# Attention and output projection of a decoder step: copies ahead of exponentials, the first norm and three weight casts inside the loop

### What does this kernel compute?

```python
z = x @ w_in                                       # 1024 -> 2816 columns and gates
o_A = stick_breaking(q_a, k_a, v_a)                # 8 heads x 64, prompt and samples
o_B = nsa_attend(q_b, compressed, selected, window)   # 8 heads x 64, three branches
m = concat(rms(o_A) * g_A, rms(o_B) * g_B) @ w_out # two norms of 512, then 1024 x 1024
h = LayerNorm(alpha * x + m)
y = LayerNorm(alpha * h + PEER(h))                 # w_q, keys, top-16 routing, 16384 experts
```

### Which lines change?

What is computed stays the same; order, queues and some places in memory change.

- **Loop, ACT:** `np_copy(u)` now stands ahead of `np_exp(u + 2)`. Tiles 0, 1 and 3 of `w_out` are cast in steps 3, 4 and 5. The squares of the first norm are cut in two: those of the prompt's 256 tokens ahead of the loop, those of the 32 sample tokens in step 6; the root of the first norm comes at the start of step 7.
- **Loop, DVE:** `np_scale(1)` stands ahead of the samples' argument, `np_scale(u + 1)` ahead of `np_max(u + 2)`. The copy of the samples' result moves from step 6 to step 5, followed by the rest part of tile 0; the addition of the squares and the rest part of tile 1 come in step 6.
- **Loop, PE:** `ss_tokens` stands ahead of the transposes and values of step 5; `rms_sums(0)` ahead of `ns_turn` in step 7.
- **SP:** the loads of tiles 0, 1 and 3 wait for `ss_tri`, the end of the samples' sums, and no longer for the last of `ss_values`.
- **Output projection:** tile 3 changes its place in the order, its buffer and its PSUM bank with tile 2; `rms_sums(1)` comes after three first halves, and the fourth behind it.
- **LayerNorm and queries:** the casts stand behind the squares, `mean` moves from DVE to ACT, `h_low` comes after all of `stretch`, and the third `w_q` tile takes its eight rest-part matmuls at the end.

The diff, without the two tables of places that go with the change of tiles 2 and 3:

```diff
@@ SP
+            sp.wait_ge(ss_tri, 1)
+            for n in (0, 1, 3):
+                load(AT_OUT + n, w_out[n])
             sp.wait_ge(ss_pv, 2)
-            for n in range(N_OUT):
+            for n in (2, 4, 5, 6, 7):
                 load(AT_OUT + n, w_out[n])
@@ PE, loop
                     np_scores(u + 2)
+                if u == 5:
+                    ss_tokens()
                 if u == 7:
+                    rms_sums(0)
                     ns_turn()
                 if u < 8:
                     np_turn(u)
-                if u == 7:
-                    rms_sums(0)
...
-                if u == 5:
-                    ss_tokens()
@@ PE, output projection and queries
             out_tile(1, range(4))
-            out_tile(2, range(4))
-            pe.wait_ge(np_o, 4)
             out_tile(3, range(4))
             rms_sums(1)
-            for c in range(4):
+            pe.wait_ge(np_o, 4)
+            out_tile(2, range(4))
+            for c in OUT_ORDER[0:4]:
                 out_tile(c, range(4, KD))
...
-                    mm(ps[:, c, 0:T], w_lo[slot][:, block_], h_hi[:, kd, :], start=False, stop=False)
+                    if c < 2:
+                        mm(ps[:, c, 0:T], w_lo[slot][:, block_], h_hi[:, kd, :], start=False, stop=False)
...
+            for kd in range(KD):
+                ins = mm(ps[:, 2, 0:T], w_lo[(AT_Q + 2) % 4][:, kd * 128:(kd + 1) * 128], h_hi[:, kd, :],
+                         start=False, stop=kd == KD - 1)
+            ins.then_inc(w_mm, 2)
@@ ACT
+            act.wait_ge(sb_o, 4)
+            A(sqb[:, 0:4, 0:TP], oT[:, 0:4, 0:TP], ACT.Square)
             act.wait_ge(ss_t, 1)
...
             for u in range(8):
-                if u + 2 < 8:
-                    np_exp(u + 2)
                 if u == 7:
+                    act.wait_ge(rm_mm, 1)
+                    deviation(srow[:, :], ps[:, 7, 0:T], 512).then_inc(rm_sd, 1)
                     act.wait_ge(ns_tb, 1)
...
                 np_copy(u)
+                if u + 2 < 8:
+                    np_exp(u + 2)
                 if u == 0:
                     ss_exp()
                 if u in (2, 3):
                     ns_exp(u - 2)
+                if u == 3:
+                    act.wait_ge(ss_pv, 1)
+                    high_of(AT_OUT)
+                if u == 4:
+                    high_of(AT_OUT + 1)
+                if u == 5:
+                    high_of(AT_OUT + 3)
                 if u == 6:
                     act.wait_ge(ss_o, 1)
-                    A(sqb[:, 0:4, :], oT[:, 0:4, :], ACT.Square).then_inc(rm_sq, 1)
-                    high_of(AT_OUT)
-                    high_of(AT_OUT + 1)
...
+                    A(sqb[:, 0:4, TP:T], oT[:, 0:4, TP:T], ACT.Square).then_inc(rm_sq, 1)
...
-            act.wait_ge(ln_mu, 1)
-            A(mean2[:, :], mean[:, :], ACT.Square).then_inc(ln_mu2, 1)
+            act.wait_ge(ln_mm, 1)
+            A(mean2[:, :], ps[:, 4, 0:T], ACT.Square, scale=1.0 / D).then_inc(ln_mu2, 1)
+            A(mean[:, :], ps[:, 4, 0:T], ACT.Copy, scale=1.0 / D).then_inc(ln_mu, 1)
@@ DVE, loop
             np_scale(0)
+            np_scale(1)
             ss_argument()
             for u in range(8):
...
-                if u == 6:
-                    dve.wait_ge(ss_tok, 1)
-                    V.tensor_copy(oT[:, 0:4, TP:T], ps[:, 7, 0:128].rearrange("p (h t) -> p h t", h=4)).then_inc(ss_o, 1)
+                if u >= 1 and u + 1 < 8:
+                    np_scale(u + 1)
                 if u + 2 < 8:
                     np_max(u + 2)
-                if u + 1 < 8:
-                    np_scale(u + 1)
...
+                if u == 5:
+                    dve.wait_ge(ss_tok, 1)
+                    V.tensor_copy(oT[:, 0:4, TP:T], ps[:, 7, 0:128].rearrange("p (h t) -> p h t", h=4)).then_inc(ss_o, 1)
+                    low_next()
+                if u == 6:
+                    squares_added(0)
+                    low_next()
```

More of the change, by code:

```diff
@@ L381, in trunk @@
         U_ALONE = NE - DT // 8
-        OUT_PLACE = (2, 3, 6, 0, 1, 6, 0, 1)
-        OUT_BANK = (4, 5, 7, 6, 0, 1, 2, 3)
-        OUT_DONE = [2 * AT_OUT + 4 + c + 1 if c < 4 else 2 * (AT_OUT + c + 1) for c in range(N_OUT)]
+        OUT_ORDER = (0, 1, 3, 2, 4, 5, 6, 7)
+        OUT_PLACE = (2, 3, 0, 6, 1, 6, 0, 1)
+        OUT_BANK = (4, 5, 6, 7, 0, 1, 2, 3)
+        OUT_DONE = [2 * AT_OUT + 4 + OUT_ORDER.index(c) + 1 if c < 4 else 2 * (AT_OUT + c + 1) for c in range(N_OUT)]
         def place(n):
@@ L927, in _ @@
                 for c in range(3):
-                    if kd % 4 == 0:
+                    if kd == 0 and c == 2:
+                        pe.wait_ge(part_hi, 2 * (AT_Q + c + 1))
+                    elif kd % 4 == 0 and c < 2:
                         lows = halves(0, AT_Q + c)
@@ L937, in _ @@
                     ins = mm(ps[:, c, 0:T], w_hi[(AT_Q + c) % 4][:, kd * 128:(kd + 1) * 128], h_lo[:, kd, :],
-                             start=False, stop=kd == KD - 1)
-                    if kd == KD - 1:
+                             start=False, stop=c < 2 and kd == KD - 1)
+                    if c < 2 and kd == KD - 1:
                         ins.then_inc(w_mm, 2)
+            lows = halves(0, AT_Q + 2)
+            pe.wait_ge(lows[0], lows[2])
+            for kd in range(KD):
+                ins = mm(ps[:, 2, 0:T], w_lo[(AT_Q + 2) % 4][:, kd * 128:(kd + 1) * 128], h_hi[:, kd, :],
+                         start=False, stop=kd == KD - 1)
+            ins.then_inc(w_mm, 2)
             pe.wait_ge(keys_in, 16)
@@ L1222, in o_high @@
                 nc.scalar.copy(o_hi[:, c, :], oT[:, c, :]).then_inc(o_h, 1)
[L1224 to L1226 removed]
+            for u in range(8):
+                if u == 7:
+                    act.wait_ge(rm_mm, 1)
+                    deviation(srow[:, :], ps[:, 7, 0:T], 512).then_inc(rm_sd, 1)
+                    act.wait_ge(ns_tb, 1)
+                    nc.scalar.copy(ptss[:, :, :], ps[:, 2:4, :])
+                    nc.scalar.copy(ptns[:, :, :], ps[0:32, 0, :].rearrange("p (a b) -> p a b", b=256))
+                    nc.scalar.copy(ptcs[:, :], ps[0:NC_, 1, 0:256]).then_inc(ns_pt, 1)
+                np_copy(u)
+                if u + 2 < 8:
+                    np_exp(u + 2)
+                if u == 0:
+                    ss_exp()
+                if u in (2, 3):
+                    ns_exp(u - 2)
+                if u == 3:
[6 more added lines that the diff above has]
+                if u == 6:
+                    act.wait_ge(ss_o, 1)
+                    A(sqb[:, 0:4, TP:T], oT[:, 0:4, TP:T], ACT.Square).then_inc(rm_sq, 1)
+            for c in range(4):
+                o_high(c)
             act.wait_ge(ns_pv, 1)
             nc.scalar.copy(os_[:, :, :], ps[:, 0:2, 0:128]).then_inc(ns_r, 1)
[L1229 to L1230 removed]
             high_of(AT_OUT + 2)
@@ L1239, in _ @@
                 o_high(c)
-            before = (None, OUT_DONE[2], OUT_DONE[3], OUT_DONE[4], OUT_DONE[0], OUT_DONE[1], OUT_DONE[6], OUT_DONE[7])
-            for c in range(KD):
-                high_of(AT_OUT + 4 + c, before[c])
-                act.wait_ge(m_pre, c + 1)
+            behind = {2: ((5, 3),), 3: ((6, 2),), 4: ((7, 4), (8, 0)), 5: ((9, 1),), 6: ((10, 6),)}
+            for m, c in enumerate(OUT_ORDER):
+                act.wait_ge(m_pre, m + 1)
                 A(sqb[:, c, :], xTs[:, c, :], ACT.Square).then_inc(ln_sq, 1)
-            act.wait_ge(ln_mu, 1)
-            A(mean2[:, :], mean[:, :], ACT.Square).then_inc(ln_mu2, 1)
+                for tile_, free in behind.get(m, ()):
+                    high_of(AT_OUT + tile_, OUT_DONE[free])
+            act.wait_ge(ln_mm, 1)
+            A(mean2[:, :], ps[:, 4, 0:T], ACT.Square, scale=1.0 / D).then_inc(ln_mu2, 1)
+            A(mean[:, :], ps[:, 4, 0:T], ACT.Copy, scale=1.0 / D).then_inc(ln_mu, 1)
             act.wait_ge(ln_sd, 1)
@@ L1627, in _ @@
             ins.then_inc(ns_o, 1)
-            low_next()
+            low(2 * (AT_OUT + 4), (AT_OUT + 2) % 4, place(AT_OUT + 2))
+            lows[0] = AT_OUT + 4
             squares_added(1)
@@ L1704, in _ @@
                     center(c + 2)
-                if c >= 4:
-                    h_low(c - 4)
-            for c in range(4, KD):
+            for c in range(KD):
                 h_low(c)
+                if c == 3:
+                    low_next()
             dve.wait_ge(h_l, KD)
```

38 lines of the change are left out of this document (8 added, 30 removed).

### Where does the old version spend its time?

One profiled execution on the slowest core, in us unless ns is written; L12 is line 12 of the kernel. 1 busy time (PEld: TensorE's weight loads), 2 busy tenths in 40 slices (PEclk: granted clock), 3 DMA queues, 4 the chain that ended last, 5 costly groups with the idle time before them and its releaser, 6 DMA issues.

```text
span 1093.1 us, 23504 instructions
## 1 busy us (share of the span) xinstructions
PE 1057.1 (97%) x7240; PEld 949.1 (87%) x7240; DVE 857.7 (78%) x1949; ACT 553.7 (51%) x1049; POOL 127.0 (12%) x151
## 2 busy tenths in 40 slices
PE   6999999879999999999999999999999999999996
PEld 6997646869999999999999999998788888888875
DVE  4424357688988988888559999978788888888887
ACT  5435456444544444444555555545555555555543
POOL 0244400000001000454000000001110101010100
PEclk9999989989999999999999999999999999999998
DMA  7655903333458766999864444458888888888862
GB/s 258 263 201 183 358 39 136 116 116 136 148 206 281 255 232 227 345 411 414 316 217 140 140 136 139 142 173 288 314 290 292 287 289 290 286 292 285 296 234 92
DMA packets 96248, 253.19 MB, mean 232 GB/s; under 512 B 11424, under 2 KB 44224, under 8 KB 95408
## 3 DMA queue, kind: packets, MB, share of 16 engines
q1 hardware_dynamic: 81840, 196.84, 51.8%
q0 software_dynamic: 14368, 55.87, 14.5%
HBM read 232.60 MB, written 22.12 MB: 233 GB/s over the span
## 4 chain that ended last, share of the span: by engine, by line
PE 85%; DMA 8%; DVE 4%; ACT 2%; issue 1%; SPq 0%; DVEq 0%; ACTq 0%
PE ps L551 13%; PE ps L552 13%; PE ps L553 12%; PE ps L1017 10%; PE ps L1018 10%; PE ps L1019 10%; DMA activations<-u_out 6%; PE ps L990 5%; PE ps L635 1%; DVE w_lo L1385 1%; PE ps L921 1%; DMA a_in<-activations 1%; DMA ring<-in_w_q_dram 1%; PE ps L1004 1%; ACT w_hi L1065 1%
## 5 line engine op out<-in xcount | busy, mean ns | idle before, releaser
L1385 DVE TENSOR_TENSOR w_lo<-ring,w_hi 128x512 fp32r<-128x512 f32 (+1 forms) x462 | 394.6, 858 | 131.8 <-ACT w_hi L1065 116.0
L1065 ACT CAST w_hi<-ring 128x512 fp32r<-128x512 f32 (+1 forms) x460 | 345.9, 752 | 100.9 <-PE ps L1019 61.8
L551 PE MATMUL ps<-h_hi,w_hi 128*128 128x256 f32 (+1 forms) x1128 | 330.1, 293 | 0.4 <-DVE w_lo L1385 0.3
L552 PE MATMUL ps<-h_lo,w_hi 128*128 128x256 f32 (+1 forms) x1128 | 321.0, 285 | 0.0
L553 PE MATMUL ps<-h_hi,w_lo 128*128 128x256 f32 (+1 forms) x1128 | 319.3, 283 | 0.0
L551 PEld LDWEIGHTS ps<-h_hi,w_hi 128*128 128x128 f32 x1128 | 214.9, 191 | 3.8 <-issue 3.0
L552 PEld LDWEIGHTS ps<-h_lo,w_hi 128*128 128x128 f32 x1128 | 214.2, 190 | 0.0
L553 PEld LDWEIGHTS ps<-h_hi,w_lo 128*128 128x128 f32 x1128 | 211.8, 188 | 0.0
L1017 PE MATMUL ps<-w_hi,y_hi 128*128 128x512 f32 x512 | 199.6, 390 | 1.1 <-DVE y_lo L1865 1.1
L1019 PE MATMUL ps<-w_lo,y_hi 128*128 128x512 f32 x512 | 199.2, 389 | 0.0
L1018 PE MATMUL ps<-w_hi,y_lo 128*128 128x512 f32 x512 | 199.2, 389 | 0.0
(11 more groups left out here) (352 smaller groups left out, 1244.5 us busy)
## 6 DMA issues: line engine op xcount, KB each, us to landing
ring<-in_uT_dram SPq DMA_DIRECT2D x128, 512.0 KB
ring<-in_v_dram SPq DMA_DIRECT2D x128, 512.0 KB
activations<-u_out SPq DMA_DIRECT2D x128, 128.0 KB
a_in<-activations SPq DMA_DIRECT2D x128, 128.0 KB, 3.9
ring<-in_w_in_dram SPq DMA_DIRECT2D x22, 512.0 KB
ring<-in_w_q_dram SPq DMA_DIRECT2D x16, 512.0 KB
ks<-in_cache_sb_dram POOLq DMA_DIRECT2D x16, 256.0 KB, 3.2
vs<-in_cache_sb_dram POOLq DMA_DIRECT2D x16, 256.0 KB, 5.4
```

The lines of the kernel that those rows point to most:

```text
L551: mm(out, hi, hi_, start=start, stop=False)
L552: mm(out, hi, lo_, start=False, stop=False)
L1065: nc.scalar.copy(w_hi[slot][:, x], ring[:, ring_slot, x]).then_inc(part_hi, 2 if half is None else 1)
L1385: V.tensor_tensor(w_lo[slot][:, x], ring[:, ring_slot, x], w_hi[slot][:, x].bitcast(F32), ALU.subtract).then_inc(part_lo[ring_slot], 2 if ...
```

### How long did it take before?

| | |
|---|---|
| median of 3 runs | 1095.44 us (1092.66 to 1098.61) |
| the profiled execution | 1094.77 us, its span 1093.1 us |
| busy: PE, weight loads, DVE, ACT | 1057.1, 949.1, 857.7, 553.7 us |
| mean granted TensorE clock | 0.986 of 2.4 GHz |
| chain that ended last | PE 85%, DMA 8%, DVE 4%, ACT 2% |
| HBM | 232.60 MB read, 22.12 MB written, 233 GB/s |

### What was expected?

PE bounds the kernel, and waits ahead of 240 us cost their length plus a clock fall to 1.2 GHz. Terms -6.2 + 4.1 - 1.5 - 2.7 - 1.1 - 1.3 = -8.7 us gave 1086.7 us, range 1082.8 to 1092.5.

### Did it help?

Change in run time: -0.74%.

The changed kernel takes 1088.31 us (median of 5 runs, 1084.19 to 1091.30) against 1095.56. The ratio is 0.9926, 95% interval 0.9906 to 0.9946, so it is faster, by some 8 us by the ratio (the medians lie 7.25 us apart); 1086.7 was forecast. Its profiled execution took 1088.31 us with a span of 1086.6, which is 6.5 us under the 1094.77 and 1093.1 of before.

The account below looks back on a forecast made before the run.

Parts of the forecast that it names:

- Head: Loop's start: 2.22 us copy wait goes, 1.1 us wait ahead of `ss_values` comes, clock holds (-5.1); -6.2 us in all.
- End of the loop: Ahead of `rms_sums(0)`: wait of 2.8 us, 2.4 more than before, then a clock fall costing 1.7; +4.1 us in all.
- the first rival: The clock holds at the end of the loop too, so the 1.7 us go: 1085.0 us; chance 0.24.
- First halves and second norm: Output projection, from the transposes of `os_` to the product behind the second norm: -3.1 us, 1.6 by products moved into the wait.
- Up to the LayerNorm: From the product behind the second norm to the LayerNorm's sums: -2.2 us, with 1.7 for the clock and -1.1 for a shorter wait.
- LayerNorm and queries: From the LayerNorm's sums to the first product with the keys: 12.0 us against 13.0 from first `stretch`, -0.3 before it; -1.3 us.
- Behind 240 us: From 240.4 us to the end PE is busy and untouched, so every microsecond saved ahead goes through; change there 0.
- The slower rival: Clock falls at the head, ahead of `rms_sums(0)` and at the second norm, 23.8 us at 1.2 GHz: 1096.9 us; chance 0.05.

Follow-up runs that it names:

- mean_dve: The changed kernel with the LayerNorm's mean back on DVE and its square on ACT taken from that mean; first `h_hi` product 5.01 us behind the sums, not 4.60.
- head_alone: The kernel before with only the loop's order changed: copies ahead of exponentials on ACT, scaling ahead of maxima on DVE; ratio 0.9952.
- ss_first: The changed kernel with the samples' exponentials ahead of those of u = 2 on ACT; ratio 0.9925.
- sums_late: The changed kernel with `rms_sums(0)` back behind `ns_turn` and the transposes of u = 7, the first norm's root behind the copies of `ns_turn`; ratio 0.9914.
- joined2: The changed kernel with first-norm sums later, samples' exponentials first, `ns_scale` and rest parts later, tile 4's first half moved, tile 5's rest part earlier; ratio 0.9904.
- cast3_later: The changed kernel with ACT's cast of tile 3 moved from behind the exponentials of u = 7 to behind the squares of step 6; 1091.99 us, executed once.

### Why the prediction came out

The time lies where it was forecast, and in part by luck. Between the means of both profiles the stretches up to the keys gain 8.9 us for a forecast 8.7. But in these means a loss that didn't come at the end of the loop (+2.0 for +4.1) is made up by smaller gains at the head (-5.0 for -6.2) and up to the LayerNorm (-1.4 for -2.2).

*Head.* The mechanism was right. The waits (none for the copy, 0.99 for a forecast 1.1) and the clock came as worked out. The size is -5.8 for -6.2 against the first profile of the kernel before, whose clock was low for 10.2 us, and -4.2 against the second, with 6.8. What the prediction didn't see is that ACT's order does it alone.

*End of the loop.* The wait was right: 2.63 us for 2.8, through the chain that was forecast, with the cast in it (0.76 of its 1.06 us are on the path). The step that failed is the fall behind it: "As 2.2 us was followed by a fall, I take it that the clock falls here as well". In both profiles of the changed kernel it holds, so the stretch costs +1.99 and not +4.1. The price of the fall was right: in mean_dve, where the clock fell behind this wait, the sums and the transposes of `os_` lie 10.75 us apart and not 9.09, 1.7 more as forecast. That the clock holds here was the first rival. Its sum for the stretches up to the keys, -10.4, is near the -10.60 of the first profiles, but the means give -8.9, so the total doesn't decide between it and the forecast; the clock in the traces does.

*First halves and second norm.* -3.12 for -3.1. The wait shrank from 2.58 to 1.00 us as forecast, by the twelve products that moved into it. Without these moves it stays as it was, 2.57 us in head_alone. The change also has moves that the diff ahead of the prediction doesn't show: ACT splits all four tiles of the first half ahead of the copy `os_`, and DVE makes the rest parts and the residuals of tiles 2 and 3 in another order. No run takes the moves of the output projection apart, so what each of them is worth is argued from the rows.

*Up to the LayerNorm.* -2.66 for -2.2 between the first profiles, and -0.23 between the second. The LayerNorm's wait was 2.74 and 2.06 us before and 1.72 and 1.73 in the changed kernel (1.6 was forecast). The 1.7 us for the clock are there in the first profile and not in the second, where the clock falls behind the second norm once more. A window of after, again:

```profile
192.10:195.00 2.90, 2.90 (x13) 2.90 (x13) 0.46 (x1) 0.44 (x1) 0.00 (x0) 0.50 0.00 0
```

*LayerNorm and queries.* -1.01 for -1.3, and this is luck, since two errors cancel. From the sums to the first `stretch` it takes 3.38 us and not 4.77, a gain of 1.4 where 0.3 was forecast. The clock, which was to fall here as before, falls only behind the sums, so that these take 0.75 us and not 1.33; and the mean, sized at 0.1 at most, is worth 0.4 with its square. From the first `stretch` to the keys it takes 13.42 us, where 13.04 were to become 12.0. The step that failed is "PE then has three products (0.4) and the eight rest-part products (1.1)". The last `h_lo` ends 10.3 us behind the first `stretch`, at 225.23, as forecast, but PE isn't waiting for it. PE runs without a wait from 216.15 to the keys, at 1.2 GHz up to 221.6, and comes to its 24 products with `h_lo` only at 224.09:

```profile
224.09 3.36 PE L943 MATMUL ps<-h_lo,w_hi 128*128 128x288 f32 x24
227.29 1.22 PE L950 MATMUL ps<-h_hi,w_lo 128*128 128x288 f32 x8
```

The Trainium skill (ScalarE: Activation LUTs, Rules for kernel authors) says that a multiplication belongs on VectorE, and gives its speed in bf16 as the reason. For these 288 float32 columns from PSUM the rows show 0.46 us on DVE and 0.40 on ACT. That mean_dve is slower by 0.4 us doesn't speak against the rule by itself, because the square changes its source there too.

*Behind 240 us.* The step "every microsecond that PE saves ahead of 240 us goes through to the end" is wrong for the first pair of profiles, 854.85 against 858.25 us from the keys on, and fits the second, 858.37 against 857.99. The stretch with the expert rows adds 0.3 to 4.5 us that differ from execution to execution, and the profiled execution before had 0.3. So the profiled execution came out at 1088.31 and not at 1086.1: 1.9 us more were gained up to the keys than forecast, and 4.1 us of chance lie outside.

The slower rival didn't come: ahead of 240 us the clock is low for 6.8 us in the first profile of the changed kernel and 10.2 in the second, against 23.8 and 20.5 before.

### What carries over to other kernels?

Look at what stands in an engine's queue behind a wait that isn't its own: the copy that PE needed stood behind exponentials that waited for maxima, and moving it was worth half to two thirds of this change (ratios 0.9964 alone and 0.9952 with DVE's part, of 0.9926). A wait that is removed uncovers the next one in the same chain (ss_first, sums_late and joined2 all show it), so remove them together and look at the next engine's order first. And profile the reference kernel twice before a difference of 0.3% between two stages is explained: here one stretch that nobody had touched moved by 3.5 us.

### What was not expected of the hardware?

The length of a wait of PE doesn't tell whether the granted clock falls behind it. `ss_values` waited 0.98 to 0.99 us in seven profiles with the same work around; in six the clock stayed at 1.00, in the seventh (cast3_later) it fell. A window of it:

```profile
147.50:150.70 3.20, 3.20 (x18) 0.33 (x10) 2.85 (x9) 2.01 (x9) 0.00 (x0) 0.56 0.30 123
```

The wait of 2.63 us was followed by no fall in three profiles, while at the second norm a wait of 1.00 us was followed by one in three profiles and by none in four. In mean_dve it fell in front of the sums of the first norm, where PE had not waited over 0.2 us since the scores of u = 7 and had done `ss_tokens` (sixteen products of 16 columns), six transposes and two values since, and again behind a wait of 1.84 us. In ss_first it fell at the first of these places too, there with a wait of 0.94 us ahead of `ss_tokens`. Two windows of mean_dve, and the wait between them:

```profile
166.20:169.50 3.30, 3.30 (x17) 2.30 (x16) 1.58 (x7) 2.95 (x10) 0.00 (x0) 0.51 0.47 161
...
172.41 0.75 PE L861 MATMUL ps<-sqb,con 128*128 128x288 f32 x2 [1.84 <-DVE sqb L1608]
...
173.20:176.30 3.10, 3.10 (x16) 2.72 (x15) 2.61 (x5) 1.12 (x3) 0.00 (x0) 0.50 0.53 157
```

There the stretch to the transposes of `os_` took 21.35 us and not 18.92. These 2.4 us are the price of both falls less a wait that is 0.8 shorter. The second fall is the one that was forecast at this place: it came in one of the six profiles with the sums ahead of `ns_turn`, and cost 1.7 us. The kernel before shows the same: with a wait of 2.22 us at the head in both its profiles, the clock was low for 10.2 us in one and for some 6.8 in the other, of which this window shows 6.4:

```profile
146.90:153.30 6.40, 6.40 (x29) 1.63 (x30) 0.93 (x3) 1.64 (x7) 0.00 (x0) 0.50 0.00 0
```

The Trainium skill (TensorE: Matmul & The Clock Gate, What's actually happening) says that the same kernel shows other numbers of slow products at its start from run to run. These rows show the like in the middle of a kernel. A forecast can give such a fall a chance and a price, and not a yes or no.
